# One layer of a hybrid diffusion backbone on eight cores: gate sums moved to the Vector engine, and five small edits at the start, in attention and at the end

## The chip, the cores and the metric

The kernel runs on all 8 NeuronCores of one Trainium2 chip. Each core does the whole layer for 1,024 of the 8,192 tokens (half of one batch element), with no traffic between cores. The time of a run is that of the slowest core, in microseconds (us). Engines are named as in the profile: PE (matmul), PEld (weight load), DVE (Vector), ACT (Scalar), POOL (GpSimd) and SP (Sync); SP and POOL also issue the DMAs, SP those that copy, POOL those that cast float32 to bfloat16.

## The reference, cut to what matters

```python
mod = silu(c) @ w_ada + b_ada                 # 6 vectors of 2048: shift1, scale1, gate1, shift2, scale2, gate2
h = rmsnorm(x, g1) * (1 + scale1) + shift1    # also for 256 context tokens, with their own mod
q, k, v, u = split(h @ w_in)                  # 12 query heads, 4 key/value heads, 4 Fourier groups
q, k = rope(rmsnorm(q, q_g)), rope(rmsnorm(k, k_g))
attn = softmax(q @ k.T / sqrt(128)) @ v       # over 256 context keys and 2048 latent keys
four = Re(fft2(u)) @ w_f                      # over positions and the channels of a group
x = x + gate1 * (concat(attn, four) @ w_out)
h2 = rmsnorm(x, g2) * (1 + scale2) + shift2
x = x + gate2 * (relu(h2 @ w1) ** 2 @ w2)
out = rmsnorm(x, final_g)
```

## The kernel before, in words

Every instruction is put into a list (`S.add`) with the names of the tiles that it reads and writes; from these a planner sets the semaphore waits. Each engine then executes its own instructions in the order in which they were added, so an instruction that waits holds up all that stand behind it on its engine. Most matmuls, transposes, elementwise operations and copies come from helpers and so carry the helper's line in the profile: L280 DMA, L283 matmul, L287 transpose, L290 elementwise, L296 copy on DVE.

**Start.** SP issues eight small and medium loads in a row, the last of them `qkg` (query and key gains); POOL issues the first three pieces of `w_ada` (256 rows by 2048, 1 MB after the cast, three buffers). DVE's first instruction (L326) multiplies part of `qkg` by -1; its second clears `STP`, into which ACT then writes silu(c). `ada_gen` multiplies a column of the modulation: for each of 16 chunks of 128 rows, four matmuls of 32 x 512 columns on PE, and after every second chunk POOL is told to load the next piece into the buffer just read. The loop over 18 token tiles that follows norms, flips and projects to V, with the shift's pieces of `w_ada` in between.

**Attention.** 32 units (8 query tiles by 4 key heads) of 9 steps are one list of 288 steps. Step k puts on PE the scores of step k+2 (2 matmuls of 384 columns), then the products with V of step k (6 of 129 columns); ACT takes one exponential of 128 x 768 per step (L844). At the end of a unit DVE divides by the sums (`norm_O`, L862 and L866), and two steps later PE flips the result (`flip_O`, 3 transposes) for DVE to copy out. Into the steps an order written by hand inserts, one at most per step: the next yield of `ada_gen` for the last three modulation vectors gate1, shift2, gate2 (`NADA` of them spread evenly from step 16), else a flip, else the next matmul of the Fourier mixer (`fourier`, from step 36; 8 matmuls for its weights, then 88). Flips and Fourier share PSUM bank 6, so a flip must not fall between the matmuls of an open Fourier sum.

**After attention.** Four blocks of the output projection over 8 token tiles, then the MLP in 16 blocks of 512 hidden columns. `load_w2` loads the block's rows of w2, and POOL multiplies them by gate2 in four pieces of 128 x 2048. The last two blocks are taken together over the 8 token tiles; after each tile ACT sums its squares, and `finish` scales the tile before it (DVE) and stores it in two halves, both under the same semaphore and the same written name, on SP.

Of the kernel before, what the change touches and what calls it, by code (L numbers as in the profile page):

```python
# [165 lines left out]
def build_program():  # L166
# [33 lines left out]
    with ExitStack() as st:  # L200
# [30 lines left out]
        dcol = AV(o, 64); o += 64  # L231
        assert o <= 6.5 * KB
# [89 lines left out]
        for t in range(2):  # L322
# [3 lines left out]
        S.add('dve', lambda e: e.tensor_scalar(out=swn, in0=swn, scalar1=-1.0, scalar2=None, op0=ALU.mult), writes=['qkg'])  # L326
        S.add('dve', lambda e: e.memset(STP, 0.0), writes=['sT'])
        S.add('act', lambda e: e.activation(out=STP[:, :, 0:2], in_=ccol_t.rearrange("p (k r) -> p k r", r=2), func=AF.Silu),
              reads=['ccol'], writes=['sT'])
        S.add('dve', lambda e: e.memset(V1[:, :, :, 128:129], 1.0), writes=['V%d' % c for c in range(18)])  # L330
# [438 lines left out]
        MODROW2 = AV(G(13), 2 * KB)  # L769
# [6 lines left out]
        for k in (['mixT_%d' % t for t in range(8)] + ['on0', 'on1', 'wcs', 'alt']  # L776
# [16 lines left out]

        def ada_rest():
            for m in ADAORD:
                yield from ada_gen(m, ADA2, 'adb', 7, MODROW2, SELR, {2: GT1, 5: GT2}.get(m), refill)

# [72 lines left out]
        def flip_O(ui):  # L870
            qt, kh = units[ui]
            for g in range(GH):
                tr(PSB(TBANK)[:, g * 128:(g + 1) * 128], ON[ui % 2][:, g * 128:(g + 1) * 128], ident,
                   reads=['on%d' % (ui % 2), 'ident'], writes=['ps%d' % TBANK])
            copy('dve', mixT[:, kh * GH:(kh + 1) * GH, qt * 128:(qt + 1) * 128],
                 PSB(TBANK)[:, 0:GH * 128].rearrange("p (g n) -> p g n", g=GH), ['ps%d' % TBANK], ['mixT_%d' % qt])
# [16 lines left out]
        NADA = 73  # L893
        emit_S(0)
        emit_S(1)
        for k, (ui, pr) in enumerate(steps):
# [8 lines left out]
            if k == 28:  # L905
                for kk in ['gt2', 'gt5'] + ['gt%d_%d' % (m, j) for m in (2, 5) for j in range(4)]:
                    S.alias(kk, late)
                dma('sp', GT1, bgate_d[:, 0, :], 'gt2', reads=['on0'], writes=['gt2'])
            if k == 100:
                dma('sp', GT2, bgate_d[:, 1, :], 'gt5', reads=['on0'], writes=['gt5'])  # L910
# [363 lines left out]
```

How the kernel before makes its waits and increments, by code:

```python
        def run(engname, eng):  # L123
            for op in per[engname]:
                for d in op['waits']:
                    if d[0] == 'c':
                        eng.wait_ge(esem[d[1]], sigval[d])
                    else:
                        eng.wait_ge(dsem[d[1]], d[2])
                if op['fn'] is None:
                    continue
                ins = op['fn'](eng)
                if op['dma'] is not None:
                    if not isinstance(ins, (list, tuple)):
                        ins = [ins]
                    for i_ in ins:
                        i_.then_inc(dsem[op['dma']], 16)
                elif op['signal']:
                    ins.then_inc(esem[engname], 1)
```

## Time and profile before

| What | Value |
|---|---|
| Time, median of 3 runs | 1705.59 us (1704.03 to 1711.31) |
| The profiled execution's own time | 1706.0 us |
| Its span on the slowest core (core 3) | 1704.5 us (the cores: 1696.0 to 1704.5) |
| PE busy | 1571.7 us, 92% of the span |
| DVE busy | 721.5 us, 42% |
| ACT busy | 566.8 us, 33% |
| POOL busy | 419.4 us, 25% |
| Mean granted TensorE clock, core 3 | 0.987 of 2.4 GHz |

The span runs from the first to the last instruction of the slowest core; the execution's time is 1.5 us longer. Busy shares are means over stages with different limits: here a start in which PE mostly waits (to about 130 us), projections, attention (405 to 675 us), and the output projection and MLP, in which PE does not stop. What an edit is worth is read from its own stage.

### The profile page before, as it was taken

What the parts mean: (1) busy time and instruction counts of PE and PEld (TensorE: products, weight loads), DVE (VectorE), ACT (ScalarE), POOL (GpSimd) and SP (SyncE); (2) the same over time, 40 slices, a digit from 0 to 9 for tenths busy, and PEclk for the clock granted to TensorE, in tenths of its full rate; (3) what the DMA queues carried; (4) which work ended last, traced back from release to release, by engine and by line L of the source; (5) the groups of instructions that cost most, each with busy time, mean ns of one, the idle gap of its engine ahead of it and who ended that gap; (6) DMA issues with size and microseconds to landing.
All of it is one profiled execution on the core that took longest, in us unless ns stands there. A gap on an engine that the chain in (4) does not pass through costs nothing.

```text
span 1704.5 us, 27990 instructions; the slowest of 8 cores (1696.0 to 1704.5 us)
## 1 busy us (share of the span) xinstructions
PE 1571.7 (92%) x9252; PEld 784.1 (46%) x9252; DVE 721.5 (42%) x1138; ACT 566.8 (33%) x942; POOL 419.4 (25%) x238
## 2 busy tenths in 40 slices
PE   0179999999999999999999999999999999999996
PEld 0035344445766666444444444444444444444442
DVE  0057687775232222466133333333333333333236
ACT  1036155335888887005311111111111111111232
POOL 1001035432100010030404422443134422442130
PEclk9979999999999999999999999999999999999998
DMA  7999988647956698646344366354645365445704
GB/s 142 155 247 280 164 136 154 101 74 109 180 105 104 122 174 134 164 60 90 59 65 76 56 94 93 56 80 70 99 62 84 54 99 79 71 63 86 124 37 161
DMA packets 90685, 185.82 MB, mean 109 GB/s; under 512 B 3888, under 2 KB 63024, under 8 KB 86832
## 3 DMA queue, kind: packets, MB, share of 16 engines
q0 software_dynamic: 78640, 142.65, 54.1%
q1 hardware_dynamic: 11904, 41.39, 7.4%
q8 instruction: 77, 1.26, 0.3%
q14 instruction: 64, 0.52, 0.1%
HBM read 318.28 MB, written 8.39 MB: 192 GB/s over the span
## 4 chain that ended last, share of the span: by engine, by line
PE 75%; DMA 9%; DVE 9%; issue 3%; ACT 2%; POOL 1%; DVEq 0%; POOLq 0%; SPq 0%; ACTq 0%
PE psum L283 74%; DMA arena<-w_ada 5%; DVE arena L290 4%; DVE arena L641 2%; DMA arena<-qkg 2%; DMA arena<-x_own 1%; PE psum L287 1%; DMA arena<-w 1%; DVE arena L296 1%; POOL arena L290 1%; DVE arena L431 1%; ACT arena L643 0%; ACT arena L645 0%; ACT arena L428 0%; DVEq L127 0%
## 5 line engine op out<-in xcount | busy, mean ns | idle before, releaser
L283 PE MATMUL psum<-arena 128*128 128x512 bf16 (+5 forms) x8572 | 1539.1, 347 | 103.4 <-DMA arena<-w_ada 50.6
L283 PEld LDWEIGHTS psum<-arena 128*128 128x128 bf16 (+3 forms) x8572 | 743.7, 99 | 868.2 <-issue 158.6
L290 DVE TENSOR_TENSOR arena<-psum,arena 128x512 f32<-128x512 f32 (+2 forms) x602 | 408.9, 715 | 636.1 <-PE psum L283 594.0
L290 POOL TENSOR_TENSOR arena<-arena 128x2048 bf16<-128x2048 bf16 (+1 forms) x104 | 312.0, 3014 | 345.9 <-DMA arena<-w 243.2
L1086 ACT ACTIVATE arena<-psum 128x512 f32<-128x512 f32 x128 | 75.3, 588 | 660.7 <-PE psum L283 660.7
L844 ACT ACTIVATE arena<-psum 128x768 bf16<-128x768 f32 x288 | 226.4, 810 | 42.9 <-PE psum L283 35.6
L280 POOL DMA_DIRECT2D arena<-w_ada x48 | 35.1, 733 | 387.5 <-PE psum L283 341.4
L290 DVE TENSOR_TENSOR arena<-arena 128x256 f32<-128x256 f32 (+3 forms) x163 | 104.5, 641 | 28.4 <-ACT arena L1153 10.8
L391 ACT ACTIVATE arena<-arena 128x2048 bf16<-128x2048 f32 x26 | 49.6, 1909 | 181.5 <-DVE arena L290 99.0
L280 POOL DMA_DIRECT2D arena<-w x24 | 25.4, 1057 | 284.2 <-PE psum L283 255.2
L1088 ACT ACTIVATE arena<-arena 128x512 bf16<-128x512 f32 x128 | 80.6, 630 | 12.3 <-ACT arena L1086 0.7
L287 PE MATMUL psum<-arena 128*128 128x128 bf16 x680 | 55.0, 222 | 13.9 <-POOL arena L290 4.1
L287 PEld LDWEIGHTS psum<-arena 128*128 128x128 bf16 x680 | 43.6, 99 | 36.3 <-issue 27.9
L296 DVE COPY arena<-psum 128x384 bf16<-128x384 bf16 (+3 forms) x44 | 18.8, 429 | 81.6 <-PE psum L283 52.9
L965 POOL DMA_DIRECT2D arena<-w x8 | 5.9, 738 | 172.7 <-PE psum L283 151.2
L296 DVE CAST arena<-psum 128x512 bf16<-128x512 f32 x26 | 18.0, 691 | 63.7 <-PE psum L283 63.7
L643 ACT ACTIVATE arena<-arena 128x4 f32<-128x4 f32 x42 | 8.6, 206 | 92.4 <-DVE arena L641 92.4
L866 DVE SCALAR_TENSOR_TENSOR arena<-psum,arena 128x128 bf16<-128x128 f32 x96 | 33.7, 351 | 10.9 <-DVE arena L866 0.9
L862 DVE RECIPROCAL arena<-psum 128x3 f32<-128x3 f32 x32 | 5.8, 180 | 76.5 <-PE psum L283 76.5
L294 ACT COPY arena<-psum 128x512 bf16<-128x512 bf16 (+1 forms) x43 | 24.5, 570 | 26.5 <-PE psum L283 23.0
L641 DVE TENSOR_REDUCE arena<-arena 128x4 f32<-128x512 f32 x42 | 28.5, 678 | 0.5 <-ACT arena L640 0.4
L1153 ACT ACTIVATE arena<-arena 128x1024 bf16<-128x1024 f32 x16 | 16.9, 1057 | 33.6 <-DVE arena L290 33.6
(44 smaller groups left out, 261.6 us busy)
## 6 DMA issues: line engine op xcount, KB each, us to landing
arena<-w_ada POOLq DMA_DIRECT2D x48, 1024.0 KB, 14.0
arena<-w POOLq DMA_DIRECT2D x24, 2048.0 KB, 17.0
arena<-x_own SPq DMA_DIRECT2D x16, 1024.0 KB, 17.8
arena<-w_in POOLq DMA_DIRECT2D x7, 2048.0 KB, 20.1
arena<-w POOLq DMA_DIRECT2D x8, 1536.0 KB, 13.3
arena<-x_oth SPq DMA_DIRECT2D x8, 1024.0 KB, 13.0
out<-arena SPq DMA_DIRECT2D x16, 512.0 KB, 3.0
arena<-w_out POOLq DMA_DIRECT2D x3, 2048.0 KB, 18.8
```

The costliest lines, as they stand in the source:

```text
L280: return S.add(eng, lambda e, out=out, in_=in_: e.dma_start(out=out, in_=in_), reads=reads, writes=writes, dma=key)
L283: S.add('pe', lambda e, o_=out, l=lhsT, r=rhs, a=start, b=stop, kw=kw: e.matmul(o_, lhsT=l, rhs=r, start=a, stop=b, **kw), reads=reads, wr ...
L287: S.add('pe', lambda e, o_=out, i_=in_, d_=idt: e.transpose(out=o_, in_=i_, identity=d_), reads=reads, writes=writes)
L290: S.add(eng, lambda e, o_=out, a=in0, b=in1, op=op: e.tensor_tensor(out=o_, in0=a, in1=b, op=op), reads=reads, writes=writes)
L294: S.add('act', lambda e, o_=out, i_=in_: e.copy(out=o_, in_=i_), reads=reads, writes=writes)
L296: S.add(eng, lambda e, o_=out, i_=in_: e.tensor_copy(out=o_, in_=i_), reads=reads, writes=writes)
L391: S.add('act', lambda e: e.activation(out=junk, in_=src, func=AF.Square, accum_out=stat[:, c:c + 1]), reads=keys, writes=[jkey, 'st%d' % c])
L641: S.add('dve', lambda e: e.tensor_reduce(out=stat[:, c:c + 4], in_=x3(SQ), axis=AX.X, op=ALU.add), reads=['sq'], writes=['st%d' % c])
L844: S.add('act', lambda e, p=p, src=src: e.activation(out=PT[p], in_=src, func=AF.Exp, scale=SCALE), reads=['ps%d' % b0, 'ps%d' % (b0 + 1)], ...
L866: S.add('dve', lambda e, g=g: e.scalar_tensor_tensor(out=ON[ui % 2][:, g * 128:(g + 1) * 128], in0=o3[:, g, 0:128], scalar=stat[:, c + g:c ...
L1086: S.add('act', lambda e, r=r, bk=banks[tg]: e.activation(out=RSC[r], in_=PS(bk), func=AF.Relu), reads=['ps%d' % banks[tg]], writes=['rsc%d ...
L1088: S.add('act', lambda e, r=r, tg=tg: e.activation(out=A2T[bb][:, j, tg * 512:(tg + 1) * 512], in_=RSC[r], func=AF.Square), reads=['rsc%d' ...
```

## The change

1. **Sign change later.** The DVE instruction that negates part of `qkg` moves from the head of DVE's list into the token loop (behind tile 3).
2. **DVE sums.** The last three modulation vectors are no longer summed by PE: DVE multiplies each 128 x 1024 half of a chunk of `w_ada` by silu(c), one value per partition (`SF`, float32), and adds it to an accumulator (`ada_cols`, 96 such instructions). PE then sums over partitions, by a matmul with a tile of ones (gate1, gate2: 4 each) or 16 matmuls of 2 columns (shift2). The loads of the gates' bias shrink from 1 MB to one row.
3. **Own bank for flips.** Flips use PSUM bank 7, and are inserted one step later in a unit; Fourier keeps bank 6, starts at step 10, and its first 8 matmuls stand between the scores of step 0 and those of step 1. `NADA` is 114, from step 12. The last unit's flip stands behind the first tile of the output projection.
4. **End.** Each half of an output tile has its own semaphore and name; a tile is finished between the two column halves of the next one; squares are summed per 512 columns with the running sum on ACT. The last tile is multiplied by the final gain ahead of its statistic (DVE), and then scaled by ACT (one half) and DVE (the other).
5. **Last gating shared.** For the last block DVE multiplies two of the four pieces of w2 by gate2, POOL the other two.

```diff
-        S.add('dve', lambda e: e.tensor_scalar(out=swn, in0=swn, scalar1=-1.0, scalar2=None, op0=ALU.mult), writes=['qkg'])
         S.add('dve', lambda e: e.memset(STP, 0.0), writes=['sT'])
...
+            if t == 3:
+                S.add('dve', lambda e: e.tensor_scalar(out=swn, in0=swn, scalar1=-1.0, scalar2=None, op0=ALU.mult), writes=['qkg'])
...
+        def ada_cols(m, p0, acc):
+            hk = ['gt%dh%d' % (m, h) for h in range(2)]
+            if m != 3:
...
+                S.add('dve', lambda e: e.memset(acc, 0.0), writes=['gt%d' % m])
+                dma('sp', acc[0:1, :], bgate_d[0:1, 0 if m == 2 else 1, :], 'gt%d' % m, writes=['gt%d' % m])
+                for _ in range(4):
+                    yield
+            for kc in range(16):
+                pi, a = p0 + kc // 2, kc % 2
+                i = pi % 4
+                for h in range(2):
...
+                        S.add('dve', lambda e, hs=hs, i=i, a=a, kc=kc: e.scalar_tensor_tensor(out=acc[:, hs], in0=ADA2[i][:, a, hs], scalar=SF[:, kc:kc + 1], in1=acc[:, hs],
+                                                                                              op0=ALU.mult, op1=ALU.add), reads=rk, writes=[hk[h]])
+                    if h == 0 and a == 0 and kc > 0:
+                        refill()
+                    yield
+            refill()
+            if m == 3:
+                for q in range(4):
+                    for i in range(4):
+                        kc = q * 4 + i
+                        mm(PS(7)[:, kc * 2:kc * 2 + 2], acc[:, kc * 128:(kc + 1) * 128], ONESF[:, 0:2], True, True, [hk[kc // 8], 'onesf'], ['ps7'])
...
+                for jb in range(4):
+                    js = slice(jb * 512, (jb + 1) * 512)
+                    mm(PS(7), ONESF, acc[:, js], True, True, [hk[jb // 2], 'onesf'], ['ps7'])
+                    copy('dve', acc[:, js], PS(7), ['ps7'], ['gt%d_%d' % (m, jb)])
+                    yield
...
-                tr(PSB(TBANK)[:, g * 128:(g + 1) * 128], ON[ui % 2][:, g * 128:(g + 1) * 128], ident,
+                tr(PSB(7)[:, g * 128:(g + 1) * 128], ON[ui % 2][:, g * 128:(g + 1) * 128], ident,
...
-        NADA = 73
+        NADA = 114
         emit_S(0)
+        for _ in range(8):
+            four_st[0] = next(g_four)
         emit_S(1)
...
-            if pr == 2 and ui > 0:
+            if pr == 3 and ui > 0:
                 flips.append(ui - 1)
-            if k >= 16 and (k - 15) * NADA // (len(steps) - 16) > (k - 16) * NADA // (len(steps) - 16):
+            if k >= 12 and (k - 11) * NADA // (len(steps) - 14) > (k - 12) * NADA // (len(steps) - 14):
                 next(g_ada, None)
-            elif flips and four_st[0] != 'open':
+            elif flips:
                 flip_O(flips.pop(0))
-                hold[0] = 1
             elif hold[0]:
                 hold[0] = 0
-            elif four_st[0] != 'end' and k >= 36:
+            elif four_st[0] != 'end' and k >= 10:
                 four_st[0] = next(g_four, 'end')
+                if four_st[0] is None:
+                    hold[0] = 1
...
-        flip_O(len(units) - 1)
...
+                if cb == 0 and t == 0:
+                    flip_O(len(units) - 1)
...
-                tt('pool', W2C[s][j], W2C[s][j], GT2, ALU.mult, ['w2s%d' % s] + ['gt5_%d' % i for i in range(4)], ['w2g%d_%d' % (s, j)])
+                tt('dve' if b == NB - 1 and j >= 2 else 'pool', W2C[s][j], W2C[s][j], GT2, ALU.mult, ['w2s%d' % s] + ['gt5_%d' % i for i in range(4)], ['w2g%d_%d' % (s, j)])
...
-                dma('sp', out_d[t * 128:(t + 1) * 128, hs], ACC[t][:, hs], 'out%d' % t, reads=ACCK(t)[2 * h:2 * h + 2], writes=['outd%d' % t])
+                dma('sp', out_d[t * 128:(t + 1) * 128, hs], ACC[t][:, hs], 'out%d_%d' % (t, h), reads=ACCK(t)[2 * h:2 * h + 2], writes=['outd%d_%d' % (t, h)])
...
+        def finish_last(t, c):
+            FL = AV(base + 16 * KB, 8 * KB)
+            for h in range(2):
+                hs = slice(h * 1024, (h + 1) * 1024)
+                S.alias('fl%d' % h, ['wb1'])
+                tt('dve', FL[:, hs], ACC[t][:, hs], FGB[:, hs], ALU.mult, ACCK(t)[2 * h:2 * h + 2] + ['fgb'], ['fl%d' % h])
+            S.add('act', lambda e: e.mul(out=FL[:, 0:1024], in_=FL[:, 0:1024], mul=stat[:, c + 2:c + 3]), reads=['st%d' % (c + 2)], writes=['fl0'])
+            S.add('dve', lambda e: e.tensor_scalar(out=FL[:, 1024:2048], in0=FL[:, 1024:2048], scalar1=stat[:, c + 2:c + 3], scalar2=None, op0=ALU.mult),
+                  reads=['st%d' % (c + 2)], writes=['fl1'])
...
+                if cp == 0 and fin:
+                    finish(*fin.pop(0))
...
-            if len(fin) > 1:
-                finish(*fin.pop(0))
-        finish(*fin.pop(0))
+        finish_last(*fin.pop(0))
```

## Rows read from the trace of the kernel before

**Rows 1.** Chain that ended last, first 190 us: start, length, what

```profile
5.73 28.01 DMA arena<-qkg
...
147.52 38.08 DMA arena<-w_ada
```

**Rows 2.** Timeline of the first 100 us, DVE and PE: start, length, idle before

```profile
33.84 0.23 DVE L326 TENSOR_SCALAR arena<-arena 128x128 f32<-128x128 f32 x1 [33.84 <-DMA arena<-qkg]
...
36.53 2.75 PE L283 MATMUL psum<-arena 128*32 128x512 bf16 x24 [36.53 <-ACT arena L328]
50.15 1.04 PE L283 MATMUL psum<-arena 128*32 128x512 bf16 x8 [10.87 <-DMA arena<-w_ada]
...
82.24 1.05 PE L283 MATMUL psum<-arena 128*32 128x512 bf16 x8 [5.30 <-DMA arena<-w_ada]
```

**Rows 3.** Windows of 4 us at the start; last columns clock, DMA share, GB/s

```profile
32.00:36.00 4.00, 0.00 (x0) 0.00 (x0) 0.83 (x3) 1.25 (x1) 0.00 (x0) 1.00 0.24 53
36.00:40.00 4.00, 2.75 (x24) 0.90 (x24) 0.00 (x0) 3.81 (x8) 1.67 (x2) 1.00 0.16 11
```

**Rows 4.** Groups by line and form, 405 to 680 us

```profile
L844 ACT ACTIVATE arena<-psum 128x768 bf16<-128x768 f32 x288 | 226.4, 810 | 42.9 <-PE psum L283 35.6
...
L283 PE MATMUL psum<-arena 128*32 128x512 bf16 x192 | 19.2, 389 | 0.0
...
L283 PE MATMUL psum<-arena 128*128 128x8 f32 x8 | 1.0, 252 | 0.0
```

**Rows 5.** Waits in attention, 405 to 675 us: total, times, longest

```profile
ACT arena L844 <- PE psum L283: 35.6, 90, 1.2
...
PE psum L287 <- DVE arena L296: 3.9, 16, 0.3
```

**Rows 6.** Timeline in and around attention

```profile
406.03 1.75 DVE L290 TENSOR_TENSOR arena<-arena 128x256 f32<-128x256 f32 x3
406.07 6.12 PE L283 MATMUL psum<-arena 128*128 128x384 bf16 x39 [3.52 <-DVE arena L290]
...
453.41 3.23 ACT L844 ACTIVATE arena<-psum 128x768 bf16<-128x768 f32 x4 [0.29 <-PE psum L283]
...
665.83 8.49 ACT L844 ACTIVATE arena<-psum 128x768 bf16<-128x768 f32 x11
...
676.77 0.33 PE L287 MATMUL psum<-arena 128*128 128x128 bf16 x3 [1.80 <-DVE arena L866]
```

**Rows 7.** Windows: busy PE, PEld, DVE, ACT, POOL, clock, DMA share, GB/s

```profile
405.00:675.00 270.00, 262.37 (x2730) 181.95 (x2730) 79.17 (x204) 226.46 (x289) 23.59 (x31) 0.99 0.79 134
...
406.00:410.00 4.00, 3.93 (x26) 2.82 (x26) 1.54 (x3) 2.69 (x4) 3.11 (x5) 0.58 0.44 69
```

**Rows 8.** Groups by line and form, DVE, whole span

```profile
L1098 DVE SCALAR_TENSOR_TENSOR arena<-arena 128x1024 f32<-128x1024 f32 x16 | 19.7, 1280 | 0.0
```

**Rows 9.** Timeline around the first and the last gating of w2

```profile
721.55 17.58 POOL L290 TENSOR_TENSOR arena<-arena 128x2048 bf16<-128x2048 bf16 x4 [15.40 <-DMA arena<-w]
...
731.38 3.80 DVE L290 TENSOR_TENSOR arena<-arena 128x512 f32<-128x512 f32 x1
...
740.38 0.69 DVE L290 TENSOR_TENSOR arena<-arena 128x512 f32<-128x512 f32 x1
...
1620.28 16.23 POOL L290 TENSOR_TENSOR arena<-arena 128x2048 bf16<-128x2048 bf16 x4 [14.71 <-DMA arena<-w]
...
1636.65 3.61 PE L283 MATMUL psum<-arena 128*128 128x512 bf16 x16 [2.55 <-POOL arena L290]
```

**Rows 10.** Timeline of the end, ACT, DVE and SP

```profile
1691.64 4.87 DVE L1098 SCALAR_TENSOR_TENSOR arena<-arena 128x1024 f32<-128x1024 f32 x4
...
1692.11 0.20 ACT L1158 ACTIVATE arena<-arena 128x1 f32<-128x1 f32 x1
...
1700.96 0.33 SPq L280 DMA_DIRECT2D out<-arena  x1
```

**Rows 11.** SP's waits, 1680 to 1705 us: total, times, longest

```profile
SPq L129 <- DMA out<-arena: 10.9, 5, 3.4
```

More of the change, by code:

```diff
@@ L329, in build_program @@
               reads=['ccol'], writes=['sT'])
+        S.add('act', lambda e: e.activation(out=SF, in_=ccol_t.rearrange("p (k r) -> p k r", r=2)[:, :, 0], func=AF.Silu), reads=['ccol'], writes=['sF'])
         S.add('dve', lambda e: e.memset(V1[:, :, :, 128:129], 1.0), writes=['V%d' % c for c in range(18)])
@@ L775, in build_program @@
         GT2 = AV(T0 + 12 * KB, 8 * KB)
-        for k in (['mixT_%d' % t for t in range(8)] + ['on0', 'on1', 'wcs', 'alt']
+        for k in (['mixT_%d' % t for t in range(8)] + ['on0', 'on1', 'wcs', 'alt', 'onesf']
                   + ['pt%d' % i for i in range(4)] + ['abt%d_%d' % (i, j) for i in range(2) for j in range(2)]):
@@ L794, in ada_rest @@
+        S.add('dve', lambda e: e.memset(ONESF, 1.0), writes=['onesf'])
         def ada_rest():
-            for m in ADAORD:
-                yield from ada_gen(m, ADA2, 'adb', 7, MODROW2, SELR, {2: GT1, 5: GT2}.get(m), refill)
+            for n, m in enumerate(ADAORD):
+                yield from ada_cols(m, n * 8, GT1 if m == 2 else GT2)
         def fourier():
@@ L1064, in build_program @@
         for j in range(4):
-            S.alias('a2t0_%d' % j, ['wfm', 'modrow', 'selr', 'alt'])
-            S.alias('a2t1_%d' % j, ['gt2'] + ['gt2_%d' % i for i in range(4)])
+            S.alias('a2t0_%d' % j, ['wfm', 'modrow', 'selr', 'alt', 'onesf'])
+            S.alias('a2t1_%d' % j, ['gt2', 'gt2h0', 'gt2h1'] + ['gt2_%d' % i for i in range(4)])
         am_i = [0]
@@ L1100, in finish @@
                       reads=['st%d' % (c + 2), 'fgb'], writes=ACCK(t)[2 * h:2 * h + 2])
[L1101 removed]
+                dma('sp', out_d[t * 128:(t + 1) * 128, hs], ACC[t][:, hs], 'out%d_%d' % (t, h), reads=ACCK(t)[2 * h:2 * h + 2], writes=['outd%d_%d' % (t, h)])
+        def finish_last(t, c):
+            FL = AV(base + 16 * KB, 8 * KB)
+            for h in range(2):
+                hs = slice(h * 1024, (h + 1) * 1024)
+                S.alias('fl%d' % h, ['wb1'])
[3 more added lines that the diff above has]
+                  reads=['st%d' % (c + 2)], writes=['fl1'])
+            for h in range(2):
+                hs = slice(h * 1024, (h + 1) * 1024)
+                dma('sp', out_d[t * 128:(t + 1) * 128, hs], FL[:, hs], 'out%d_%d' % (t, h), reads=['fl%d' % h], writes=['outd%d_%d' % (t, h)])
         def stageB(bs, t, cp):
@@ L1149, in build_program @@
             c2 = newstat(3)
+            c3 = newstat(3)
             for cp in range(2):
                 stageB((NB - 2, NB - 1), t, cp)
-                hs = slice(cp * 1024, (cp + 1) * 1024)
-                S.add('act', lambda e, t=t, c_=c2 + cp, hs=hs, cp=cp: e.activation(out=JH[:, hs], in_=ACC[t][:, hs], func=AF.Square, accum_out=stat[:, c_:c_ + 1]),
-                      reads=ACCK(t)[2 * cp:2 * cp + 2], writes=['junkH', 'st%d' % (c2 + cp)])
-            tt('dve', stat[:, c:c + 1], stat[:, c2:c2 + 1], stat[:, c2 + 1:c2 + 2], ALU.add, ['st%d' % c2, 'st%d' % (c2 + 1)], ['st%d' % c])
+                if cp == 0 and fin:
+                    finish(*fin.pop(0))
+                for q in range(2):
+                    n_ = cp * 2 + q
+                    hs = slice(n_ * 512, (n_ + 1) * 512)
+                    c_ = (c2, c2 + 1, c2 + 2, c3)[n_]
+                    S.add('act', lambda e, t=t, c_=c_, hs=hs: e.activation(out=JH[:, hs], in_=ACC[t][:, hs], func=AF.Square, accum_out=stat[:, c_:c_ + 1]),
+                          reads=[ACCK(t)[n_]], writes=['junkH', 'st%d' % c_])
+                    if n_:
+                        in0, k0 = (stat[:, c2:c2 + 1], 'st%d' % c2) if n_ == 1 else (stat[:, c:c + 1], 'st%d' % c)
+                        S.add('act', lambda e, c=c, c_=c_, in0=in0: e.activation(out=stat[:, c:c + 1], in_=in0, func=AF.Identity, bias=stat[:, c_:c_ + 1], scale=1.0),
+                              reads=[k0, 'st%d' % c_], writes=['st%d' % c])
             S.add('act', lambda e, c=c: e.activation(out=stat[:, c + 1:c + 2], in_=stat[:, c:c + 1], func=AF.Ln, scale=1.0 / D, bias=EPS),
@@ L1160, in build_program @@
             fin.append((t, c))
-            if len(fin) > 1:
-                finish(*fin.pop(0))
-        finish(*fin.pop(0))
-        S.add('sp', None, reads=['outd%d' % t for t in range(8)])
+        finish_last(*fin.pop(0))
+        S.add('sp', None, reads=['outd%d_%d' % (t, h) for t in range(8) for h in range(2)])
         S.emit(nc, st)
```

32 lines of the change are left out of this document (22 added, 10 removed).

## The prediction

> **What bounds the kernel now.** I read the chain of waits first, then a timeline or windows for each stage in which the change sits. The execution took 1706.0 us (span 1704.5), beside a median of 1705.59; the sum below is made against the 1706.0 and half a microsecond comes off at the end.
>
> The start is bound by DMA, and for a while by one small load. The chain stands on `qkg` from 5.73 to 33.74 us [rows 1]: DVE's first instruction waits 33.84 us for it, the clearing of `STP` and silu(c) stand behind, and PE begins at 36.53, when it runs 24 matmuls in 2.75 us without a break, that is, all three pieces of `w_ada` that could be requested were there already [rows 2]. The reader should see what this does to the DMA engines: their share falls to 0.24 and 0.16 between 32 and 40 us [rows 3], because the next piece is requested only when PE has read the first. Later the chain stands on `w_ada` again, up to 185.6 us [rows 1], so what is lost in the hole is not made up before.
>
> Attention is a race between ACT and PE. Of its 269.3 us ACT computes 226.4 and idles 42.9, and 35.6 of these, in 90 waits, end with a matmul [rows 4, 5]. In a stretch with nothing inserted 11 exponentials take 8.49 us [rows 6], 0.772 us a step; the mean step is 269.3/288 = 0.935. DVE is busy for 79.17 of 270 us [rows 7]. Two edits sit on single waits of PE: 1.80 us behind attention [rows 6] and 2.55 us for POOL's fourth piece of w2 ahead of the last two blocks [rows 9]. The span ends with scaling and with stores that wait for one another [rows 10, 11].
>
> **Start.** With the sign change gone from DVE's head, `STP` is clear in the first microsecond, and PE reads each piece as it lands. The pieces already lie one behind the other on POOL's queue, so the fourth is requested while the second and third are still under way, and the queue no longer runs dry. What is won is the hole: (1 - 0.24) x 4 + (1 - 0.16) x 4 = 6.4 us of idle DMA [rows 3] as the low value. From above: the fourth piece is read at 50.15, while a piece in a full queue comes every 5.30 + 1.04 = 6.3 us [rows 2]; if the third ended at 35.5, the fourth would come near 42, so 8.3 us. All that follows is requested by what came before it, so the shift is handed on. I take 7.5. The negation itself costs DVE 0.23 us in the token loop, where nothing waits behind it. If another limit stands behind the DMA (x loads, PE in the V loop), the gain is down to 0; this is a rival below.
>
> **Attention, what goes.** (a) 192 column matmuls, four side by side, occupy PE for 19.2 us, 0.40 for each of 48 groups [rows 4]. ACT shows a gap of 0.29 at such a step [rows 6]: 48 x 0.29 = 13.9; I take 14, and 10 to 19.2 as bounds. (b) Flips and Fourier in one bank: PE waits 3.9 us in 16 flips for DVE's copy [rows 5], and ACT's gaps there are longer than PE's. Of ACT's 35.6 us, 14 belong to (a), some 6 to the eight broadcasts of the gates and 4 to the first steps; of the 12 that are left I take 8, with 4 and 12 as bounds. (c) Eight Fourier weight matmuls leave the steps: 1.
>
> **Attention, what comes.** (d) The same eight stand between the scores of steps 0 and 1. PE idles there for 3.52 us, until 406.07, but the second four need DVE's copy of the first four, and DVE is at work on the last queries until 406.03 + 1.75 = 407.8 [rows 6]; a copy and four matmuls later it is 409.5. Step 1 starts 3.4 us later than now: +3.4. (e) 16 small float32 matmuls in place of 4: 12 x 0.25 = +3 [rows 4]. (f) The 96 DVE sums. The nearest row is `finish`'s instruction of the same form, 128 x 1024: 1.28 us [rows 8], 1.22 back to back [rows 10]. That is 96 x 1.25 = 120 us more on an engine with 79 of 270. Does it fit? While sums run, 114 slots in 274 steps give 0.416 sums a step, 0.52 us; the old work adds 79.17/288 = 0.27; together 0.79. The other side of the step is 0.772, plus about 0.11 for a Fourier matmul (0.21 of PE, of which a step has some 0.1 free) in 88 of the 231 steps up to step 241, plus flips: 0.82. DVE fits with nothing to spare. A result that PE waits for (the copy of a Fourier sum, `norm_O` ahead of its flip) now stands behind a sum of 1.25 us; flips one step later and the held step after each Fourier copy leave about that much room. I take +2, with 0 below and above +18: if in each unit DVE waits for PE three times about 0.3 us (the gap that ACT shows for a handover), its step is 0.89, 0.07 over 0.82 in 231 steps, 16, and the rest at the two ends of a vector.
>
> Sum of attention: -14 - 8 - 1 + 3.4 + 3 + 2 = -14.6, rounded to -15; from the bounds, -24 to +1. Where the stall goes: ACT becomes the pace in steps without Fourier. The pieces of `w_ada` keep up: one is read in 9.6 steps, 7.9 us, and comes in 6.3. The prefetch of `w_out` is issued at step 241, not 223, 47 steps or 38 us ahead of use.
>
> **After attention.** PE waits 1.80 us for the last unit's result before its flip [rows 6]. Behind the first output tile this wait is covered by 16 matmuls: -1.8; without that cover it would be back whole.
>
> **Last gating.** POOL needs 16.23 us from the landing at 1620.28, and PE stands still for 2.55 [rows 9]. With two pieces each, POOL's are done after 8.1; DVE's cost by the 0.69 of 128 x 512 at most 4 x 0.69 = 2.8 each. But POOL and DVE do not work beside each other on such operands: during the first gating a DVE sum of two SBUF tiles lasts 3.80 instead of 0.69 us, and POOL's four take 17.58 instead of 16.23 [rows 9]. So I add them: 8.1 + 5.6 = 13.7, done at 1634.0, against 1634.1 when PE needs the last piece. -2.4, between 0 and -2.55. The Trainium skill (SBUF — State Buffer, "Who interferes with whom") gives this as a lock: a DVE operation with two SBUF inputs and a GpSimd operation that reads SBUF hold the shared read port in turn, each for its whole length. By that rule the four pieces end when the sum says, at 1634.0; by a reading without the lock they would end at 1628.4, and PE's wait is gone in both. The trace agrees (3.80 us). DVE has nothing else to do then; what stands behind its two pieces is the first eviction of the last two blocks, at 1637.
>
> **End.** Now DVE scales tiles 6 and 7 in one row of four instructions, 1691.64 to 1696.5, though the statistic of tile 7 is there at 1692.3 [rows 10]. And stores wait for stores: SP waited 10.9 us in five waits for a landing [rows 11]; the last store is issued at 1700.96 [rows 10] and lands with the span's end, 3.5 us later. After: tile 6 is scaled before PE ends, tile 7 times the gain ends two instructions after its last sum, near 1693, ACT and DVE scale one half each by about 1694, both stores are out at 1694.2. A store takes 3.5 us by the last one; with two in flight I allow 4 (an estimate), so the end is near 1698 instead of 1704.5: -6.5. Bounds -4 (scaling 2 us later, slow stores) and -7.5 (3.0 us for a store).
>
> **Sum.** -7.5 - 15 - 1.8 - 2.4 - 6.5 = -33.2. 1706.0 - 33.2 = 1672.8, and 1672.5 beside the median.
>
> **Rivals.**
> *DVE paces attention* (18 us in (f)). For: 0.79 against 0.82, in a queue that can't let a short copy pass a long sum. Against: no two sums are adjacent steps. Then attention gains nothing and the time is 1672.5 + 15 = 1687.5.
> *The start gives nothing*, since the x loads or PE's V loop set the end of the stage. For: the x loads wait for buffers that other engines free. Against: these are filled on request. 1680.
> *Slower: the sums last longer in place.* One mechanism: bfloat16 and float32 inputs with transfers landing beside them. The other edits give 18.2; attention must take 269.3 + 18.2, 0.998 a step, so a sum must last (0.998 - 0.27 - 0.1)/0.416 = 1.5 us for the whole to turn slower; at 2 us the step is 1.2, the stage 274 x 1.2 + 14 x 0.8 = 340, 71 over now, and the time 1706 + 71 - 18 = 1759. Against: the row of 1.28 has 1024 elements of float32, more bytes than here.
> *The clock falls in attention.* PE loses work and then idles some 0.1 us in most steps. Between 406 and 410 us, after an idle stretch, the granted clock was 0.58 and a step took 1.23 us (26 matmuls in 3.93, 8 to a step); 33/(1.23 - 0.88) = 95 such steps would eat the whole gain, all 288 give 354 us and 1706 + 85 - 18 = 1773. Against: 0.99 over the stage, which holds 90 waits already [rows 7]. The Trainium skill (TensorE: Matmul & The Clock Gate, "A second HAM failure mode: psum-queue depth-cycling") says that short idling between groups of matmuls can make the clock swing between its two levels; no stretch of attention but its beginning shows it.
>
> **How the numbers follow.** Forecast 65%, DVE paces 15%, start gives nothing 12%, slower sums 4%, clock 2%; 2% for something not seen. The forecast's own range is 1664 to 1681 (start 0.9 either way, attention 7, end 2.5); with the first two rivals, 1663 to 1688 holds 8 in 10. Faster by over 0.5% (8.5 us, about what a measurement here can tell): forecast, both rivals, 0.92; within 0.03; slower 0.05.
>
> **What would show it.** PE's first matmuls at about 16 us and no hole in the DMA share before 40; the last piece of the shift's `w_ada` some 7 us earlier. Attention 253 to 256 us, ACT idle below 30, DVE about 190 to 195 busy (79, less 8 for the evictions that go, and 120), sums at 1.22 to 1.28. No wait of PE for POOL before the last two blocks. The last two stores issued within 1 us of each other, the end 9 us behind the last matmul. It is wrong if sums last over 1.4 us, if ACT's idle stays above 38, or if the chain at 180 us ends at the same time as now.

## The result, and the profile after

The changed kernel takes 1696.84 us (median of 10 runs), the kernel before on the same chip 1709.06 (10 runs): a ratio of 0.993, 95% interval 0.9917 to 0.9943. The forecast was 1672.5 with a range of 1663 to 1688: the sign was right, but of the 33 us of gain that were forecast 21 are missing (the other 3 of the 24 are the kernel before, which took 1705.59 when the forecast was made and 1709.06 here). The profiled execution took 1697.9 us (span 1696.4, core 2). All medians here are over every run, and ratios leave out the runs in which half of the chip ran at a lower clock.

One line of the diff above is wrong: the changed kernel reads `if flips:` where the diff shows `elif flips:`. Flips and Fourier matmuls therefore go also into steps that hold a sum, and Fourier's last matmul stands in step 134, the prefetch of `w_out` that follows it in step 136. The prediction was worked out with the misread line, which puts that last matmul in step 241, the step that it names.

Where the time went, by stage (medians of the eight cores, each read from the core's first and last exponential and its last matmul):

| Stage | Before | After | Difference | Predicted |
|---|---|---|---|---|
| span's start to first exponential | 402.6 | 394.8 | -7.8 | -7.5 |
| attention, first to last exponential | 269.2 | 273.4 | +4.2 | -15 |
| to the last matmul | 1014.0 | 1010.9 | -3.1 | -4.2 |
| last matmul to the end | 15.0 | 9.5 | -5.5 | -6.5 |

The four differences give -12.2. Of the 21 us that are missing, 19 are in attention. The start first: PE's timeline, two windows of 4 us (last columns: clock, DMA share, GB/s), and one piece of the chain that ended last, of the changed kernel.

```profile
14.93 1.05 PE L284 MATMUL psum<-arena 128*32 128x512 bf16 x8 [14.93 <-DMA arena<-w_ada]
24.94 1.04 PE L284 MATMUL psum<-arena 128*32 128x512 bf16 x8 [8.96 <-DMA arena<-w_ada]
```

```profile
32.00:36.00 4.00, 1.04 (x8) 0.17 (x8) 1.28 (x1) 0.64 (x4) 0.00 (x0) 1.00 1.05 180
36.00:40.00 4.00, 0.00 (x0) 0.00 (x0) 0.00 (x0) 0.00 (x0) 0.71 (x1) 1.00 1.01 154
```

```profile
136.55 37.78 DMA arena<-w_ada
```

The hole of [rows 3] is gone, and the chain leaves `w_ada` at 174.3 where it left it at 185.6 [rows 1], on another core; over all cores the stage is 7.8 shorter.

Attention: groups by form, windows (PE, PEld, DVE, ACT, POOL, clock, DMA share, GB/s) and waits, core 2.

```profile
L890 ACT ACTIVATE arena<-psum 128x768 bf16<-128x768 f32 x288 | 223.6, 810 | 49.0 <-PE psum L284 42.3 <-issue 0.2
...
L816 DVE SCALAR_TENSOR_TENSOR arena<-arena 128x1024 f32<-128x1024 bf16 x94 | 117.3, 1275 | 8.9 <-DMA arena<-w_ada 8.4 <-DMA arena<-bgate 0.6
```

```profile
398.00:670.00 272.00, 247.60 (x2535) 179.88 (x2553) 191.51 (x300) 223.16 (x288) 23.12 (x31) 0.97 0.67 113
```

```profile
ACT arena L890 <- PE psum L284: 42.3, 35, 11.1
...
PE psum L284 <- DMA arena<-dft_alt: 10.2, 1, 10.2
DVE arena L816 <- DMA arena<-w_ada: 8.4, 1, 8.4
...
PE psum L288 <- DVE arena L912: 6.4, 1, 6.4
...
PE psum L284 <- DVE arena L297: 4.5, 3, 3.0
```

Set these against [rows 4, 5, 7]. The sums cost what was priced (1.275 us; DVE 191.5 busy, 190 to 195 predicted), the mean clock is 0.97, 0.99 before. ACT's waits for PE were 90, the longest 1.2 us; now they are 35, the longest 11.1, and ACT idles 49.0 us, over the 38 that the prediction named as a sign of being wrong. Small waits have gone and a few long ones have come; two of those end with a transfer: `dft_alt`, which the prediction does not name, and a piece of `w_ada`, which it held to keep up. Here they are in the timelines of PE, POOL and DVE, and in the table of DMA issues from 400 to 430 us (KB each, us to landing).

```profile
401.56 2.12 PE L284 MATMUL psum<-arena 128*128 128x128 f32 x18 [2.97 <-DVE arena L297]
...
428.00 2.30 PE L284 MATMUL psum<-arena 1*128 1x512 bf16 x10 [10.22 <-DMA arena<-dft_alt]
...
574.51 0.48 PE L288 MATMUL psum<-arena 128*128 128x128 bf16 x3 [6.43 <-DVE arena L912]
```

```profile
401.98 1.45 POOL L281 DMA_DIRECT2D arena<-w_ada  x2
403.43 0.53 POOL L281 DMA_DIRECT2D arena<-dft_alt  x1
...
534.88 1.77 POOL L281 DMA_DIRECT2D arena<-w_out  x2 [0.92 <-PE psum L284]
541.37 0.70 POOL L281 DMA_DIRECT2D arena<-w_ada  x1 [4.71 <-DVE arena L297]
```

```profile
arena<-w_ada POOLq DMA_DIRECT2D x2, 1024.0 KB, 22.7
arena<-dft_alt POOLq DMA_DIRECT2D x1, 2.0 KB, 24.4
```

```profile
570.43 2.48 DVE L816 SCALAR_TENSOR_TENSOR arena<-arena 128x1024 f32<-128x1024 bf16 x2 [8.38 <-DMA arena<-w_ada]
572.83 0.17 DVE L908 RECIPROCAL arena<-psum 128x3 f32<-128x3 f32 x1
573.10 1.26 DVE L912 SCALAR_TENSOR_TENSOR arena<-psum,arena 128x128 bf16<-128x128 f32 x3
```

First, `dft_alt`: the fifth matmul of the first Fourier sum reads a row of 2 KB. Its load is issued by POOL at 403.43, right behind pieces of `w_ada` of 1 MB, and lands 24.4 us later. With Fourier's start at step 36 nobody waited for it; at step 10 PE does, 10.2 us (7.0 to 10.2 over the eight cores), and step 15 lasts 11.9 us. The Trainium skill (DMA: Bandwidth & Descriptors, "Two DMAs through the same engine are not ordered") says that descriptors within one queue of one DMA engine start in order. The trace fits that, 24.4 us for 2 KB. Second, `w_out`: at the end of Fourier, now at 534.9 us, POOL issues 2 MB of `w_out` ahead of the piece of `w_ada` at 541.37. DVE's sum waits for that piece until 570.43, `norm_O` stands behind the sum, the flip behind `norm_O`, and one step lasts 7.9 us. These two take 11.1 + 7.1 us more than ordinary steps; 272.5 us of attention on core 2 less these 18.2 is 254.3, the predicted length. On the other seven cores the same subtraction leaves 256.8 to 260.7; what these have besides is a lower clock for longer, which is taken up below. Third, the last block of `w_out` lands 17.3 us after its issue on core 2 and 13.7 to 15.7 on the others; core 2 loses 4.2 us there, core 3 1.2, the other six nothing (core 2, PE's waits after 670 us):

```profile
PE psum L284 <- DMA arena<-w_out: 4.2, 1, 4.2
```

The mean clock hides what the long waits leave behind. While PE waits for `dft_alt` the granted clock falls to 0.50, that is 1.2 GHz, and it is back at 2.4 GHz only some microseconds after PE has begun again (windows of core 2):

```profile
424.00:428.00 4.00, 0.00 (x0) 0.03 (x1) 0.00 (x0) 0.00 (x0) 0.00 (x0) 0.50 0.71 140
428.00:432.00 4.00, 3.94 (x26) 2.64 (x27) 0.87 (x2) 1.70 (x3) 0.00 (x0) 0.60 0.00 0
432.00:436.00 4.00, 4.00 (x46) 2.97 (x44) 2.66 (x6) 3.77 (x5) 0.00 (x0) 1.00 0.02 6
```

It also falls on five of the eight cores while PE works without a break, in the middle of shift2's 16 small matmuls. These last 3.7 us on the other three cores and 4.5 to 5.1 on these five (a window of core 0):

```profile
586.00:590.00 4.00, 4.00 (x26) 3.66 (x26) 0.19 (x1) 0.16 (x1) 0.00 (x0) 0.59 1.03 164
```

The end, core 2's timeline: ACT and DVE scale their halves at the same time, SP's last issue follows at 1692.3, and the span ends at 1696.4, with 3.3 us from issue to landing. DVE's row of four instructions in [rows 10] has gone, and SP's waits of 10.9 us in five [rows 11] are 2.3 us in two.

```profile
1690.60 1.15 ACT L1158 ACTIVATE arena<-arena 128x1024 f32<-128x1024 f32 x1
1690.63 0.75 DVE L1159 TENSOR_SCALAR arena<-arena 128x1024 f32<-128x1024 f32 x1
```

### The profile page after: what moved, and what is told of

Read it like the earlier page. It is cut to its first block, busy times and chain, and to the rows that moved or that the text cites. A ratio compares the mean times of both kernels' runs of the same rounds, so it can differ in the third digit from the quotient of the medians.

```text
span 1696.4 us, 27654 instructions; the slowest of 8 cores (1680.1 to 1696.4 us)
## 1 busy us (share of the span) xinstructions
PE 1551.4 (91%) x8936; PEld 782.8 (46%) x9084; DVE 841.5 (50%) x1229; ACT 578.6 (34%) x1000; POOL 414.9 (24%) x236
## 4 chain that ended last, share of the span: by engine, by line
PE 76%; DMA 15%; DVE 5%; issue 2%; ACT 2%; POOL 0%; DVEq 0%; ACTq 0%; POOLq 0%; SPq 0%
PE psum L284 75%; DMA arena<-w_ada 9%; DMA arena<-x_own 2%; DVE arena L291 2%; DMA arena<-dft_alt 1%; DMA arena<-w_in 1%; DMA arena<-w_out 1%; PE psum L288 1%; DVE arena L432 1%; DVE arena L644 1%; ACT arena L392 0%; ACT arena L1056 0%; ACT arena L429 0%; DVE arena L816 0%; DVE arena L1053 0%
## 5 line engine op out<-in xcount | busy, mean ns | idle before, releaser
L284 PE MATMUL psum<-arena 128*128 128x512 bf16 (+3 forms) x8256 | 1520.6, 346 | 118.2 <-DMA arena<-w_ada 78.1
L284 PEld LDWEIGHTS psum<-arena 128*128 128x128 bf16 (+1 forms) x8404 | 742.6, 99 | 866.1 <-issue 161.7
L291 DVE TENSOR_TENSOR arena<-psum,arena 128x512 f32<-128x512 f32 (+2 forms) x594 | 403.2, 715 | 617.0 <-PE psum L284 574.5
L291 POOL TENSOR_TENSOR arena<-arena 128x2048 bf16<-128x2048 bf16 (+1 forms) x102 | 308.2, 3035 | 329.4 <-DMA arena<-w 221.5
L291 DVE TENSOR_TENSOR arena<-arena 128x256 f32<-128x256 f32 (+3 forms) x159 | 113.8, 717 | 33.1 <-DMA arena<-w 14.5
L816 DVE SCALAR_TENSOR_TENSOR arena<-arena 128x1024 f32<-128x1024 bf16 x94 | 117.3, 1275 | 8.9 <-DMA arena<-w_ada 8.4
L288 PE MATMUL psum<-arena 128*128 128x128 bf16 x680 | 55.0, 222 | 17.3 <-DVE arena L912 6.4
L405 DVE TENSOR_SCALAR arena<-arena 128x2048 bf16<-128x2048 f32 x18 | 23.0, 1279 | 35.9 <-ACT arena L396 35.9
L297 DVE CAST arena<-psum 128x512 bf16<-128x512 f32 x26 | 17.8, 684 | 18.6 <-PE psum L284 18.5
```

The lines of the kernel that those rows point to most:

```text
L284: S.add('pe', lambda e, o_=out, l=lhsT, r=rhs, a=start, b=stop, kw=kw: e.matmul(o_, lhsT=l, rhs=r, start=a, stop=b, **kw), reads=reads, wr ...
L288: S.add('pe', lambda e, o_=out, i_=in_, d_=idt: e.transpose(out=o_, in_=i_, identity=d_), reads=reads, writes=writes)
L291: S.add(eng, lambda e, o_=out, a=in0, b=in1, op=op: e.tensor_tensor(out=o_, in0=a, in1=b, op=op), reads=reads, writes=writes)
L297: S.add(eng, lambda e, o_=out, i_=in_: e.tensor_copy(out=o_, in_=i_), reads=reads, writes=writes)
L816: S.add('dve', lambda e, hs=hs, i=i, a=a, kc=kc: e.scalar_tensor_tensor(out=acc[:, hs], in0=ADA2[i][:, a, hs], scalar=SF[:, kc:kc + 1], in ...
```

## The experiments

The theory after the result: the terms of the sum hold, and attention lost two transfers that stand in POOL's queue in the wrong order. The rival: DVE paces attention, and removing one wait only shows the next. Ratios are to the kernel before on the same chip (1706.87 us for the first four; 1705.03 for read_alt, read_alt_spread, start_only and ends_only; 1703.84 for flip_shared, sum_pad and spread_b7).

**alt_early.** `dft_alt` gets its own place and is loaded some 60 us earlier, during the query projections.

```diff
                 if cb == 1 and t == 1:
+                    S.alias('alt', ['ropr%d' % i for i in range(4)])
+                    dma('pool', ALT, alt_d[:, :], 'alt', writes=['alt'])
...
-        dma('pool', ALT, alt_d[:, :], 'alt', writes=['alt'])
```

> The changed kernel, with one transfer moved: the one-row table of signs for the Fourier mixer (dft_alt) is loaded into another place, some 60 us earlier, ahead of the four pieces of w_ada. Theory (order of transfers): PE's wait of 10.2 us at step 15 is gone, attention falls by 9 to 11 us from 270 to 277, and the kernel from 1697 to about 1687. Rival (DVE's queue sets the pace, the wait only shows where): PE meets another wait soon after, attention falls by less than 4 us.

Measured 1685.78 us, 0.9876 (0.9862 to 0.9889); attention 264.0 (median of the cores). Issued there, with no `w_ada` ahead of it, the row of 2 KB lands 3.4 us after its issue (core 2's loads of `dft_alt`), so the 24.4 came from the queue and not from the row:

```profile
DMA to landing us min/median/max: 3.4/3.4/3.4
```

PE's wait for it is gone, the other two stay (waits, core 2):

```profile
DVE arena L818 <- DMA arena<-w_ada: 8.3, 1, 8.3
...
PE psum L288 <- DVE arena L914: 6.4, 1, 6.4
```

**wo_late.** The prefetch of `w_out` moves to step 223, close to where the kernel before has it (step 225).

```diff
-                if four_st[0] == 'end':
-                    prefetch_wo()
+            if k == 223:
+                prefetch_wo()
```

> The changed kernel, with the prefetch of w_out put at step 223, as before the change, and not at the end of the Fourier mixer (step 134). Theory (order of transfers): the piece of w_ada that DVE needs at step 174 is no longer behind 2 MB of w_out, DVE's wait of 8.4 us and PE's of 6.4 us at the flip go, attention falls by 6 to 8 us, the kernel to about 1690. Rival (the pieces are late by themselves, since DVE reads a piece slower than PE did): the wait stays or moves, under 3 us.

Measured 1686.41, 0.9877 (0.9862 to 0.9892); attention 265.8. Now `dft_alt` is what is left, and DVE's wait for a piece shrinks (core 5):

```profile
PE psum L284 <- DMA arena<-dft_alt: 8.6, 1, 8.6
...
DVE arena L816 <- DMA arena<-w_ada: 1.8, 1, 1.8
```

**alt_wo.** Both edits.

> Both: the table of signs early and the prefetch at step 223. Theory: both gains add, attention 253 to 258 us, the kernel 1678 to 1682, faster than before the change by 1.4 to 1.8%. Rival (DVE's queue): attention stays above 264, the kernel above 1688.

Measured 1676.19, 0.9816 (0.9803 to 0.983); attention 257.2. In attention the two gains add to within a microsecond, 9.4 and 7.6 by themselves and 16.2 together: hardly anything comes back. The rival fails.

**as_read.** The change as the prediction read it, with `dft_alt` left where it is.

```diff
-            if flips:
+            elif flips:
```

> The change as the prediction read it: a flip or a Fourier matmul is inserted only in a step without a DVE sum (elif in place of if), so that the Fourier mixer ends at step 241. Theory: the prefetch of w_out no longer stands ahead of the pieces of w_ada, so the 6 to 8 us at step 174 go, but the table of signs is now wanted at step 17 instead of 15 and is still some 9 us late; attention about 264 to 268, the kernel near 1689. Rival (DVE's queue): no different from the change, 1695 to 1698.

Measured 1679.01, 0.9843 (0.9827 to 0.9859): 10 us better than I expected. Attention is 258.9 although PE still waits for `dft_alt` (6.5 us on core 0, 7.6 on core 5). The line does three things, and I had counted one: the prefetch comes after the pieces (8 us; DVE now waits for no piece on any core), the late block of `w_out` is not waited for on any core (4 us on the slowest), and a step that has a sum gets no matmul besides. In alt_wo a step with a sum and a Fourier matmul takes 0.92 us, and one with nothing inserted 0.77; in read_alt, below, a Fourier step takes 0.90 and all others but flips 0.73 to 0.76, perhaps because ACT makes up in an emptier step what it lost in the one before. Over the stage that is 257.2 against 250.8.

**read_alt.** as_read and alt_early together: the prediction's own reading of the change, without the transfer that it overlooked.

> The changed kernel with both edits: flips only in steps without a sum (so that the prefetch of w_out comes at step 241) and dft_alt loaded in the query projections. If the two late transfers are all that the attention term missed, the 7 to 9 us that PE still waits for dft_alt in as_read go, attention lasts 250 to 253 us on every core and the time is 1679 - 7.5 = 1671.5 (1670 to 1673.5), what the sum of the prediction gave. Rival, DVE paces the stage as soon as no transfer does: the steps get longer by what the wait gave back, and the time stays at 1677 to 1679.

Measured 1665.66, 0.9771 (0.9753 to 0.9788), 39 us under before and 31 under the change, from which it differs by two edits of order alone: the fastest of these versions with the reference's result. Attention lasts 250.8, and DVE waits for no piece of `w_ada` on any core. Windows and waits of core 0:

```profile
400.00:643.00 243.00, 239.83 (x2495) 177.52 (x2524) 187.68 (x292) 218.34 (x286) 18.38 (x24) 0.98 0.71 125
```

```profile
ACT arena L892 <- PE psum L284: 24.0, 28, 5.6
...
PE psum L284 <- DVE arena L297: 5.5, 1, 5.5
```

The one long wait of PE that is left is term (d), the Fourier weights between the scores of steps 0 and 1. The other long step is (e)'s, in which PE works.

**read_alt_spread and spread_b7.** read_alt with these eight matmuls one to a step, from step 2; in spread_b7 they use bank 7.

```diff
-        for _ in range(8):
-            four_st[0] = next(g_four)
...
-            elif four_st[0] != 'end' and k >= 10:
+            elif four_st[0] != 'end' and k >= 2:
```

> The same, and the eight Fourier weight matmuls go back into single steps, from step 2 on, instead of standing between the scores of steps 0 and 1. If the 5 to 6.6 us between the first two exponentials come from PE, which waits there for a DVE copy that stands behind the last queries' work, the second exponential is back at 1.4 us after the first, attention gets 4 to 5 us shorter (about 1 us comes back as eight insertions) and the time is 1667 (1665.5 to 1669). Rival, the last queries' work on DVE holds up the first steps whatever PE does: the wait moves a few steps on and the time stays within 1.5 us of read_alt.

> read_alt_spread with the eight weight matmuls in bank 7, which nobody uses until step 12, instead of bank 6, which the last queries' flips use in steps 4, 6 and 8. If in read_alt_spread the five long steps of 1.8 to 2.7 us (steps 4 to 11) came from that shared bank, they fall to 1.6 or less, attention takes 246 to 247 us and the time is 1661 to 1663. Rival: they come from DVE being late with the last queries whatever the bank: within 1.5 us of read_alt, 1664 to 1667.

In both orders another matmul writes to the bank between the four matmuls of a weight sum (in bank 6 the last queries' flips, in bank 7 the two V bias matmuls of steps 2 and 5, which my expectation overlooked), so Fourier's weights are not the reference's; only the times are read. Measured 1665.48 (0.9771) and 1664.52 (0.9778, 0.9762 to 0.9793): no gain. The second exponential comes 1.4 to 1.6 us after the first again, not 6.5, but the steps up to 11 take what it gave back: the first 13 take 17.5 to 18.7 us in read_alt, 17.8 to 19.8 and 17.5 to 18.8 in these two, 13.2 to 14.3 before. PE's timeline of spread_b7 (core 7):

```profile
397.45 2.06 PE L284 MATMUL psum<-arena 128*128 128x128 f32 x20 [1.16 <-DVE arena L297]
...
403.13 1.12 PE L284 MATMUL psum<-arena 128*128 128x128 f32 x10 [1.54 <-DVE arena L291]
```

So moving the eight matmuls by a few steps gains nothing: PE then waits for DVE's copies and products there. How much of this is the shared bank and how much DVE's work on the last queries was not separated.

**flip_shared.** read_alt with flips back in bank 6, outside open Fourier sums and followed by a held step.

```diff
+            fb = TBANK if ui < len(units) - 1 else 7
-            elif flips:
+            elif flips and four_st[0] != 'open':
                 flip_O(flips.pop(0))
+                hold[0] = 1
```

> read_alt with flips back in Fourier's bank 6, and so kept out of open sums and followed by a held step, as in the kernel before (the last unit's flip stays as it is). By the prediction's term (b) the own bank is worth 8 us (4 to 12): attention 258 us instead of 250 and the time 1673 to 1674. Rival: with the sums on DVE the flip's handover costs PE less than before, or Fourier has the room to wait: under 3 us, 1668 at most.

Attention is 252.9, 2.1 us over read_alt, 3.0 by the means of the cores: the own bank is worth 2 to 3 us there, not 8, and the rival holds for the stage. The whole took 1671.86, 0.9807 (0.9784 to 0.983). The three runs that the ratio counts are 1667.9, 1669.2 and 1674.5, so the distance from read_alt is 2 to 9 us and not better known. The trace is of the slowest of them, and there something besides attention costs time: on cores 4, 6 and 7 PE waits 1.8 to 3.8 us for a block of `w_out`, as core 2 of the changed kernel did (core 6):

```profile
PE psum L284 <- DMA arena<-w_out: 3.8, 1, 3.8
```

What makes that block late on some cores and not on others was not tried. The edit also puts off the prefetch of `w_out`: core 0 issues it 222 us after the first exponential, and 212 in read_alt.

**sum_pad.** read_alt with a short instruction behind each sum, to measure how much room DVE has. It multiplies by 1.0.

```diff
+                    ps = slice(h * 1024, h * 1024 + 512)
+                    S.add('dve', lambda e, ps=ps: e.tensor_scalar(out=acc[:, ps], in0=acc[:, ps], scalar1=1.0, scalar2=None, op0=ALU.mult), reads=rk, writes=[hk[h]])
```

> read_alt with one more DVE instruction behind each of the 96 sums: the first 512 columns of the accumulator times 1.0, an estimated 0.4 to 0.7 us each, 38 to 67 us in all. In read_alt DVE is busy 184 of 234 us in the middle of attention, 0.64 us of a step of 0.81. If DVE has that room, as the trace says, 0.4 us (0.14 a step) vanish in it and attention grows by under 6 us; at 0.7 us (0.24 a step) DVE is over the step and attention grows by 15 to 25. If the prediction's account is right that the sums fit with nothing to spare (0.79 of 0.82), the whole addition shows: attention grows by 33 us or more.

Measured 1704.09, 1.0007 (0.9993 to 1.0022): the whole gain is gone. Attention is 286.3, 35.6 over read_alt. Groups, windows, DVE's and PE's timelines and one of PE's waits, core 4:

```profile
L818 DVE SCALAR_TENSOR_TENSOR arena<-arena 128x1024 f32<-128x1024 bf16 x94 | 120.0, 1277 | 0.0
L821 DVE TENSOR_SCALAR arena<-arena 128x512 f32<-128x512 f32 x96 | 41.0, 427 | 10.6 <-DVE arena L818 0.5
```

```profile
400.00:680.00 280.00, 249.65 (x2488) 183.56 (x2517) 225.69 (x388) 219.10 (x285) 18.33 (x24) 0.95 0.60 108
```

```profile
460.49 1.26 DVE L916 SCALAR_TENSOR_TENSOR arena<-psum,arena 128x128 bf16<-128x128 f32 x3
461.66 0.68 DVE L297 CAST arena<-psum 128x512 bf16<-128x512 f32 x1
462.26 1.28 DVE L818 SCALAR_TENSOR_TENSOR arena<-arena 128x1024 f32<-128x1024 bf16 x1
```

```profile
461.89 0.48 PE L288 MATMUL psum<-arena 128*128 128x128 bf16 x3 [2.73 <-DVE arena L916]
```

```profile
PE psum L288 <- DVE arena L916: 15.3, 10, 3.3
```

An added instruction lasts 0.43 us with some 0.1 of idle time ahead of it, 41.0 + 10.6 = 52 us in all, and 36 of them show. I had taken DVE's busy share (188 of 243 us, 0.77) for room and expected under 6. The room is about 16 us, 6%. With `norm_O` behind sums in one queue, the flip waits and PE stands (2.73 here, 15.3 us in ten waits), with DVE busy for 0.81 of the window and not for 1.

**start_only and ends_only.** The kernel before with the sign change moved alone, and with the last gating and the new end alone.

> The kernel before with the sign change moved alone. If the start's gain is handed on to the end, all later stages begin 7 to 8 us earlier and the time is 7 to 8 us under that of before, 1699 to 1700. Rival, attention or the output projection waits for a transfer that does not come earlier and gives part of it back: 1703 or more.

> The kernel before with the last gating shared and the new end, nothing else. By the trace of the changed kernel (5.5 us less behind the last matmul, no wait of PE for the last pieces of w2, which was 1.0 to 2.9 us on seven of eight cores): 5.5 + 2 = 7 to 8 us, 1699 to 1700. Rival, DVE's two pieces delay the evictions of the last two blocks, and PE gets its wait back there: 1701 to 1702.

Measured 1695.76, 0.9947 (0.9929 to 0.9965), and 1695.07, 0.9942 (0.9924 to 0.996): 9 and 10 us, each with some 3 either way. By the traces, taken on one chip, the first exponential starts at 390.5 in start_only and at 398.0 in ends_only, -7.6. From the last exponential to the end, start_only takes 1015.1 + 15.2 us and ends_only 1013.0 + 9.5: -7.8. ends_only has the start of the kernel before, whose own trace has 402.6, on another chip; so the start's gain rests on this pair more than on the table. PE's wait for POOL ahead of the last two blocks is 1.0 to 3.3 us on seven cores of start_only and on none of ends_only (in the kernel before 0.3 to 2.9, and at least 1.0 on six cores, where the expectation says seven). The shared gating, DVE's and POOL's pieces one by one in ends_only (core 6):

```profile
1617.65 2.29 DVE L290 TENSOR_TENSOR arena<-arena 128x2048 bf16<-128x2048 bf16 x1 [14.28 <-DMA arena<-w]
...
1617.70 6.20 POOL L290 TENSOR_TENSOR arena<-arena 128x2048 bf16<-128x2048 bf16 x1 [13.39 <-DMA arena<-w]
...
1619.86 6.18 DVE L290 TENSOR_TENSOR arena<-arena 128x2048 bf16<-128x2048 bf16 x1
...
1623.87 6.12 POOL L290 TENSOR_TENSOR arena<-arena 128x2048 bf16<-128x2048 bf16 x1
```

The four end one behind the other, at 1619.94, 1623.90, 1626.04 and 1629.99: the distances are 4.0, 2.1 and 4.0 us, where a piece of POOL by itself takes 4.06 [rows 9]. A record after the first is longer than the piece by itself, since it begins while the other engine's piece still runs.

## Why the prediction was right, and where it failed

*The step that failed* is the end of the attention part: "The pieces of `w_ada` keep up ... The prefetch of `w_out` is issued at step 241". With the line as it stands in the change it is issued at step 136, in the middle of the pieces, and one of them comes 29 us after its issue. wo_late shows the price, 10 us by the medians (1696.84 to 1686.41, on different chips; by the ratios 9), as_read that the misread line is worth 18 with its other consequences (15 by the ratios). In as_read and read_alt, where the line is as the prediction read it, DVE waits for no piece on any core, so the step failed by the order of issues and not by the price of a piece.

*The second failure* is an omission in the same part: Fourier's start was moved from step 36 to step 10, and none of the terms asks which transfers its first sum reads. alt_early shows 9 to 11 us. Of the two, this one would have cost even the prediction's own reading of the change. Without it that reading gains 39 us (read_alt), where 33 were forecast: the other terms were too cautious by 6 together. Either failure alone would have left the time inside the forecast's range (as_read 1679.0, alt_early 1685.8); it took both to leave it.

*Start, right:* 7.5 predicted, 7.8 between the kernels and 7.6 between start_only and ends_only. The rival "start gives nothing" is out.

*Attention, mechanisms right, sizes off.* read_alt has the same edits without late transfers, so its steps can be set against those of before, as means over eight cores. (a) A step with a group of four column matmuls took 1.098 us, one with nothing inserted 0.753: 48 x 0.345 = 16.6, 14 predicted. (b) A flip's step goes from 1.048 to 0.847, 31 x 0.20 = 6.2, where 8 were predicted; 2 to 3 of these are the bank's by flip_shared, and the rest was not taken apart. The prediction's reason for the 8, the shared bank, is thus shown for less than half of them. (c) 1.3, 1 predicted. (d) The second exponential comes 6.5 us after the first instead of 1.5: +5.0, 3.4 predicted; the two spread kernels show that it isn't had back by moving the matmuls into the next steps. (e) The step with shift2's matmuls lasts 4.85 where the step for the same vector took 1.53: +3.3, 3 predicted; it is 4.21 on the three cores whose clock stays up in it and 4.7 to 5.8 on the others. (f) A step with a sum lasts 0.730, no longer than an empty one: 96 x 0.023 = 2.2 gained, where 2 were to be lost. The 88 Fourier steps go from 0.917 to 0.899, 1.6. Together -16.6 - 6.2 - 1.3 + 5.0 + 3.3 - 2.2 - 1.6 = -19.6, beside 268.4 - 249.1 = 19.3 for the whole (from the first exponential's start to the last one's), 15 predicted. The prediction's bounds for the stage, -24 to +1, do not take every term at its bound; that gives -26 to +9. The measured +4.2 lies outside the first and inside the second, though not for the reasons priced there.

*DVE, right by a narrow margin.* "DVE fits with nothing to spare" held: sum_pad puts the room at some 16 us of 250. The rival that DVE paces attention did not come true in the change, but 0.4 us more to a sum takes the whole gain back. Sums last 1.275, far from the 1.5 of the slower rival.

*The clock, a rival with 2%, came true in part.* Within attention the granted clock is 1.2 GHz for 17 us on core 2 of the changed kernel and for 20 to 31 on the others; the kernel before has 3 to 6. PE works for 6.6 us of these stretches on core 2 and for 13 to 22 on the others, and attention without the two long steps is 254.3 there and 256.8 to 260.7 on the others, longer where PE worked longer at 1.2 GHz. Between two windows shown above PE's matmuls fall from 46 at 1.00 to 26 at 0.60; by an estimate that takes half of PE's work in these stretches as lost, the clock costs 3 us on core 2 and 6 to 11 on the others, 1.5 to 2.7 before. In read_alt the stretches are 7 us on the three cores with attention of 247.7 to 247.8, and 10 to 14 on the five with 250.5 to 251.8. On every core most of this comes with the long waits, not in most steps as the rival had it; no run changes the clock alone, so its price is not shown apart.

*Last flip and last gating, right:* both waits are gone on all eight cores, and the stage is 3.1 shorter, 4.2 predicted; the prediction took the wait for POOL from core 3, 2.55 us, and the mean over the cores is 1.55. Last gating: done 12.3 us after landing, 13.7 predicted. Of that, POOL's two pieces by themselves are 8.1 [rows 9], DVE's first piece took 2.29 and its second ended 2.1 after POOL's, not 2.8 each, and the times add as the prediction has it. That is the lock that the prediction quoted from the Trainium skill (SBUF — State Buffer, "Who interferes with whom"); the trace agrees, 12.3 us with one piece ending at a time.

*End, right:* 5.5 to 5.7 against 6.5; the end is 9.5 us behind the last matmul, 9 predicted.

## What to carry to other kernels

Work that is moved earlier takes its loads with it: list what its first instruction reads, and where each load stands in its queue; a few KB behind megabytes were as late here as the megabytes, 24.4 us. A prefetch tied to the end of a piece of work moves with that end, and pushes back whatever is behind it in the queue. DVE at a busy share of 0.77, with another engine waiting for its short results, was nearly full: test the room of such an engine with an added instruction before planning on it. A mean clock of 0.97 hid stretches at 1.2 GHz at and behind the long waits: look at the windows, and count the slow work after a wait as part of its price.

## What the runs showed of the hardware that was not expected

A load of 2 KB landed 24.4 us after its issue behind loads of 1 MB in the same queue, and 3.4 us after it with none ahead. POOL's gating of 128 x 2048 bfloat16 takes 4.06 us alone [rows 9] and 6.1 to 6.2 beside DVE's, whose two take 2.29 and 6.18; the four end one behind the other, the last after 12.3 us. Sixteen float32 matmuls of two columns took 3.7 us at 2.4 GHz and 4.5 to 5.1 on the five cores where the clock fell to 1.2 GHz among them, although PE did not stop.
